# Square roots moved to ScalarE, last gathers parted, residual summed in PSUM, constants and meta rows loaded in quarters, output pairs loaded one at a time

## The edit

1. Seven roots are taken by ScalarE from PSUM in one instruction, with the scale and the epsilon (new constants `eps`) inside; the VectorE `tensor_scalar` that did `x/total + eps` before each is gone. This is done for the three frame norms, the layer norm, the group norm, the norm ahead of the experts and the final norm.
2. The selector rows: VectorE makes `eyetok * weight` once for all 32 picks ahead of the dots, and ScalarE scales row i by the Gelu value.
3. The last two gathers are parted: `u` halves for picks 30 and 31, then `v` halves, indexed by `half_of` into a view of the table by half rows.
4. The residual `hx` is summed in PSUM by a matmul with the identity, `x5_raw` is read from PSUM, and ScalarE makes `hx_own`.
5. The second block's constants load in four quarters behind tiles 13, 15, 17 and 19; the meta rows are added in four quarters behind tiles 36, 42, 48 and 54 of the feed-forward layer.
6. `out + 1`, `out + 2` and the pair after them wait only for the pair before them to land; the wait for the fourth `carry_sum` is gone.
7. The decays: `exp` takes the rate as its scale, `e_prev` is read from a shifted `cum`, `e_end` is gone (`kappa_end` and `beta_end` are made with `chunk_decay`), and ScalarE forms `k_mix`.

```diff
+                if t in (13, 15, 17, 19):
+                    quarter = slice((t - 13) // 2 * N_SECOND // 4, ((t - 13) // 2 + 1) * N_SECOND // 4)
+                    sp.dma_start(second_sb[:, quarter], second[:, quarter]).then_inc(second_loaded, 16)
-                if t == 14:
-                    sp.dma_start(second_sb, second).then_inc(second_loaded, 16)
...
-                if o == O["out"] + 1:
-                    sp.wait_ge(carry_sum, 4)
+                if o in (O["out"] + 1, O["out"] + 2):
+                    behind_own(o - 1)
                 if own_before(o) == O["branch"]:
+                    behind_own(o - 1)
                     sp.wait_ge(tm_sum, 8)
...
-            pool.dma_start(hx[:, :, N_META:FRAME], meta_t[:, :, N_META:FRAME], accum_op=ALU.add).then_inc(meta_added, 16)
+            for q in range(4):
+                pool.wait_ge(tiles_used, B_FFN + 36 + 6 * q)
+                pool.dma_start(hx[:, 2 * q:2 * q + 2, N_META:FRAME], meta_t[:, 2 * q:2 * q + 2, N_META:FRAME],
+                               accum_op=ALU.add).then_inc(meta_added, 16)
...
+            for n in range(PARTED):                      # PARTED = PICKS - 2
                 if n in (0, 8, 16):
                     pool.wait_ge(experts_known, n // 8 + 1)
                 if n >= SLOTS:
                     pool.wait_ge(values_used, n - SLOTS + 1)
+                gather(n, None, n % SLOTS)
+            pool.wait_ge(experts_known, 4)
+            for n in range(PARTED, PICKS):
+                pool.wait_ge(values_used, n - SLOTS + 1)
+                gather(n, 0, n % SLOTS)
+            for n in range(PARTED, PICKS):
+                pool.wait_ge(values_used, parted_slot(n) + PICKS - SLOTS + 1)
+                gather(n, 1, parted_slot(n))
...
+            pe.matmul(psum[:, 7, 0:2 * P], const("ident"), hx[:, :, OWN:T2].rearrange("p (j h) t -> p h j t", h=2), start=True, stop=False,
+                      skip_group_check=True)
...
-            turn_rows(out_rows, 7, 0, 2).then_inc(rows_turned, 1)
+            for h in range(2):
+                mm = pe.matmul(psum[:, 7, h * P:(h + 1) * P], out_rows[:, h * P:(h + 1) * P], const("ident"), start=False, stop=True,
+                               skip_group_check=True)
...
-                dve.wait_ge(norm_sums, sums_done(n))
-                dve.tensor_scalar(rms[:, 0:width], psum[:, bank, 0:width], 1.0 / total, eps,
-                                  ALU.mult, ALU.add).then_inc(norm_mean, 1)
                 dve.wait_ge(norm_root, n + 1)
                 step(dve.reciprocal(rms[:, 0:width], rms[:, 0:width]))
...
-            dve.tensor_scalar(gn_sd, by_head(psum[:, 5, 0:4 * TO]), 1.0 / HD, GN_EPS, ALU.mult, ALU.add).then_inc(gn_formed, 1)
...
-            dve.tensor_tensor(by_chunk(hx_own), psum[:, 7, 0:2 * P]..., by_chunk(hx[:, :, own]), ALU.add).then_inc(hx_ready, 1)
-            dve.tensor_tensor(x5_raw, hx_own, colv("ffn2")..., ALU.mult).then_inc(hx_ready, 1)
+            dve.tensor_tensor(x5_raw..., psum[:, 7, 0:2 * P]..., colv("ffn2")..., ALU.mult).then_inc(hx_ready, 1)
...
+            dve.tensor_tensor(sel_rows, const("eyetok").unsqueeze(1).to_broadcast([P, PICKS, TO]),
+                              weight.unsqueeze(2).to_broadcast([P, PICKS, TO]), ALU.mult).then_inc(pick_shift, 1)
...
-                if j >= 1:
-                    weigh(j - 1)
-            weigh(PICKS - 1)
...
-            dve.tensor_scalar(final_root[:, 0:1], psum[:, 5, 0:1], 1.0 / D, EPS, ALU.mult, ALU.add).then_inc(norm_mean, 1)
...
-                act.wait_ge(norm_mean, n + 1)
-                act.activation(rms[:, 0:width], rms[:, 0:width], ACT.Sqrt).then_inc(norm_root, 1)
+                act.wait_ge(norm_sums, sums_done(n))
+                act.activation(rms[:, 0:width], psum[:, bank, 0:width], ACT.Sqrt, scale=1.0 / D,
+                               bias=colv("eps", 0, 1)).then_inc(norm_root, 1)
...
             for i in range(PICKS):
                 act.wait_ge(dots_done, i + 1)
                 act.activation(acts[:, i:i + 1], dots[:, i:i + 1], ACT.Gelu, scale=rms_tok).then_inc(acts_done, 1)
+                act.wait_ge(acts_done, i + 1)
+                act.activation(sel_rows[:, i, :], sel_rows[:, i, :], ACT.Copy, scale=acts[:, i:i + 1]).then_inc(sel_ready, 1)
```

More of the change, by code:

```diff
@@ L377, in bass_transformer_pair @@
         e_neg = room(4, T2)
-        e_end = room(4, T2)
+        k_mix = room(4, T2)
         e_cum = room(4, TO)
@@ L387, in bass_transformer_pair @@
         stay = tm[:, 0, 0:14]
+        k_stay = tm[:, 0, 14:18]
         G_L, G_LT, G_MT, G_L2, G_L2T, G_QT, G_RT = range(7)
@@ L464, in bass_transformer_pair @@
         chosen = room(2, PICKS)
+        PARTED = PICKS - 2
+        parted_slot = lambda n: n - PARTED
         expert_of = room(PICKS).bitcast(U32)
+        half_of = room(2, PICKS - PARTED).bitcast(U32)
         soft = room(2, GH)
@@ L500, in bass_transformer_pair @@
         up_ready = sem("up_ready")
+        K_MIXED, G_UP = 9, 13
         kk_product = sem("kk_product")
@@ L533, in bass_transformer_pair @@
         cv_formed = sem("cv_formed")
-        CV_DIFF, CV_VARIANCE, CV_SCALED = 1, 2, 3
+        CV_DIFF, CV_SCALED = 1, 2
         cv_act = sem("cv_act")
@@ L537, in bass_transformer_pair @@
         gn_formed = sem("gn_formed")
-        GN_DIFF, GN_SQUARES, GN_VARIANCE, GN_ROOT = 1, 2, 3, 4
+        GN_DIFF, GN_SQUARES, GN_ROOT = 1, 2, 3
         gn_sum = sem("gn_sum")
@@ L543, in bass_transformer_pair @@
         hx_ready = sem("hx_ready")
-        HX_READY, X5_READY = 1, 2
+        X5_READY = 1
         rms_tok_ready = sem("rms_tok_ready")
@@ L657, in own_wait, with value_wait @@
             return own_slots[s]
+        def value_wait(eng, n):
+            if n >= PARTED:
+                eng.wait_ge(row_landed[parted_slot(n)], 16 * (PICKS // SLOTS + 1))
+            else:
+                eng.wait_ge(row_landed[n % SLOTS], 16 * (n // SLOTS + 1))
+            return row_ring[:, n % SLOTS, D:2 * D]
         def row_wait(eng, n):
@@ L722, in _, with behind_own @@
                 load_tile(w2_in, B_IN2 + t, t)
+            def behind_own(o):
+                s, turn = own_place[o]
+                sp.wait_ge(own_landed[s], 16 * turn)
             def load_homed(n):
@@ L777, in _ @@
             pool.wait_ge(feats_ready, 2)
-            pool.wait_ge(cexp_ready, 5)
+            pool.wait_ge(cexp_ready, 3)
             pool.memset(state[:, :, 0, :], 0.0).then_inc(state_ready, 1)
@@ L799, in _, with gather @@
                         conv_multiply(m)
-            for n in range(PICKS):
+            by_half = expert_uv.rearrange("e (h d) -> (e h) d", h=2)
+            def gather(n, half, signal):
+                if half is None:
+                    dst, table, index = row_ring[:, n % SLOTS, :], expert_uv, expert_of[:, n:n + 1]
+                else:
+                    dst, table = row_ring[:, n % SLOTS, half * D:(half + 1) * D], by_half
+                    index = half_of[:, half, n - PARTED:n - PARTED + 1]
+                pool.indirect_dma_start(dst, None, table, bass.IndirectOffsetOnAxis(ap=index, axis=0)).then_inc(row_landed[signal], 16)
+            for n in range(PARTED):
                 if n in (0, 8, 16):
@@ L1151, in _ @@
                 if t == 3:
-                    pe.wait_ge(norm_mean, 3)
+                    pe.wait_ge(norm_root, 3)
                 project_raw(slot, psum[:, t, 0:TX], TX, 0).then_inc(tiles_used, 1)
@@ L1247, in low_rank @@
                 if n == 0:
-                    pe.wait_ge(second_loaded, 16)
+                    pe.wait_ge(second_loaded, 64)
                 pe.wait_ge(lowrank_ready, (1, 1, 2)[n])
@@ L1265, in _ @@
             pe.wait_ge(kk_formed, KK_SQUARES)
-            pe.wait_ge(up_ready, 12)
+            pe.wait_ge(up_ready, G_UP)
             for m in range(4):
@@ L1572, in _ @@
             second_products(1, 0)
-            pe.wait_ge(cv_formed, CV_VARIANCE)
+            pe.wait_ge(cv_act, CV_ROOT)
             own_gates(1)
@@ L1696, in _ @@
                 pe.wait_ge(sel_ready, i + 1)
-                row = row_wait(pe, i)[:, D:2 * D]
+                row = value_wait(pe, i)
                 for j, q in quarters:
@@ L2018, in _ @@
             split_low(dve, B_FFN + 2)
-            norm_scale(2, TX, 3)
+            norm_scale(2, TX)
             dve.sem_inc(ffn_conv_g, 2)
@@ L2096, in _ @@
             low(2)
-            norm_scale(4, T2, 3)
+            norm_scale(4, T2)
             norm_pair(0, hx, T2, "mix2")
@@ L2133, in _ @@
             low(8)
[L2134 to L2138, removed]
             shift(F_V, zv[:, 0, :], 8)
+            dve.wait_ge(up_ready, K_MIXED)
+            step(dve.tensor_tensor(k_new, k_mix, k_z, ALU.mult))
             dve.wait_ge(kk_product, KK_SUM)
@@ L2147, in _ @@
             shift(F_V + 2, zv[:, 2, :], 10)
-            dve.wait_ge(cexp_ready, 4)
-            dve.tensor_tensor(kappa_end, k_new, e_end, ALU.mult).then_inc(kappa_ready, 1)
+            dve.wait_ge(cexp_ready, 3)
```

(65 more changed lines are left out.)

40 lines of the change are left out of this document (14 added, 26 removed).

## The program it belongs to

```python
def rmsnorm(x, g):
    y = x * lax.rsqrt(jnp.mean(x * x, axis=-1, keepdims=True) + RMS_EPS)
    return y * g

def second_block(x, meta_tokens, ...):
    h = jnp.concatenate([meta, x], axis=1)                 # x: output of the first block
    z = rmsnorm(h, g_mix) @ w_in
    conv_val, conv_gate, rwkv_in, gate_logits = jnp.split(z, IN_SPLITS, axis=-1)
    y_a = conformer_conv(conv_val, conv_gate, ...)         # a layer norm in it
    y_b = rwkv7_mix(rwkv_in, mu_shift, w0, w_up, ...)      # decay = exp(-exp(-0.5) * sigmoid(..)), group norm
    gate_a, gate_b = jnp.split(jax.nn.sigmoid(gate_logits), 2, axis=-1)
    h = h + (gate_a * y_a + gate_b * y_b) @ w_o
    h = h + peer_ffn(rmsnorm(h, g_ffn), w_q, sub_keys, expert_u, expert_v)
    return rmsnorm(h, g_final)[:, N_META:]

def peer_ffn(x, ...):
    # per token: 8 heads x 16 picks e, softmax gate
    act = gelu(einsum('td,ted->te', x, expert_u[e]))
    return einsum('te,ted->td', gate * act, expert_v[e])
```

## Where the time went without the edit

| | us |
|---|---|
| median of 3 runs | 670.04 (669.61 to 676.07) |
| profiled execution, its own time | 670.6 |
| its span, slowest core (core 5) | 669.0 |
| spans of the 8 cores | 655.8 to 669.0 |
| PE busy | 545.1 (81%) |
| DVE busy | 430.9 (64%) |
| ACT busy | 285.0 (43%) |
| POOL busy | 71.6 (11%) |
| mean granted TensorE clock, core 5 | 0.887 |

### Its profile

How to read it: one execution, slowest core, us unless ns; L and a number is a source line. 1 busy time by engine, 2 the same in 40 slices (tenths; PEclk the granted TensorE clock), 3 DMA queues, 4 the chain that set the end, 5 groups by cost and what they waited for, 6 DMA issues and landing times.

```text
span 669.0 us, 13634 instructions; the slowest of 8 cores (655.8 to 669.0 us)
## 1 busy us (share of the span) xinstructions
PE 545.1 (81%) x4975; PEld 456.1 (68%) x4975; DVE 430.9 (64%) x826; ACT 285.0 (43%) x528; POOL 71.6 (11%) x50
## 2 busy tenths in 40 slices
PE   6999999999897999999997899899988680333333
PEld 6997998869797999999986777698876350000000
DVE  3768865748785888888886777565364237544453
ACT  5556474647444555555565565432431011200101
POOL 0000000001000000000000000542020004345420
PEclk8999999999998999999997899999999595555555
DMA  7798724553685777656661244850929936999994
GB/s 200 218 306 211 181 87 127 150 165 70 181 214 174 234 238 228 187 190 189 190 190 64 63 129 173 264 192 30 273 93 307 334 114 194 332 336 338 342 334 143
DMA packets 30401, 133.50 MB, mean 200 GB/s; under 512 B 3312, under 2 KB 5872, under 8 KB 22656
## 3 DMA queue, kind: packets, MB, share of 16 engines
q1 hardware_dynamic: 24656, 98.09, 48.1%
q0 software_dynamic: 5680, 34.54, 16.0%
HBM read 132.49 MB, written 0.13 MB: 198 GB/s over the span
## 4 chain that ended last, share of the span: by engine, by line
PE 60%; DMA 18%; DVE 12%; issue 6%; ACT 3%; DVEq 0%; POOL 0%; ACTq 0%; SPq 0%; POOLq 0%
PE psum L836 17%; DMA big<-expert_uv,big 11%; PE psum L894 7%; PE psum L878 7%; PE psum L1346 5%; PE psum L1193 4%; PE psum L1140 3%; DMA ring<-w_ffn 3%; DMA ring<-w_in 2%; DVE w_lo L615 2%; PE psum L1429 2%; PE psum L850 1%; ACT w_hi L601 1%; PE psum L860 1%; PE psum L926 1%
## 5 line engine op out<-in xcount | busy, mean ns | idle before, releaser
L615 DVE TENSOR_TENSOR w_lo<-ring,w_hi 128x1024 fp32r<-128x1024 f32 x107 | 130.7, 1221 | 31.5 <-ACT w_hi L601 30.8
L601 ACT ACTIVATE w_hi<-ring 128x1024 fp32r<-128x1024 f32 x107 | 112.8, 1057 | 62.1 <-DVE big L2033 24.4
L836 PE MATMUL psum<-x_hi,w_hi 128*128 128x256 f32 (+1 forms) x368 | 105.9, 288 | 7.5 <-DVE w_lo L615 4.8
L836 PE MATMUL psum<-x_lo,w_hi 128*128 128x256 f32 (+1 forms) x368 | 105.2, 286 | 0.0
L836 PE MATMUL psum<-x_hi,w_lo 128*128 128x256 f32 (+1 forms) x368 | 105.1, 286 | 0.0
L1699 PE MATMUL psum<-big 128*32 128x256 f32 x256 | 34.4, 631 | 77.8 <-DVE big L2443 77.8
L1699 PEld LDWEIGHTS psum<-big 128*32 128x32 f32 x256 | 7.6, 142 | 104.0 <-issue 104.0
L836 PEld LDWEIGHTS psum<-x_hi,w_hi 128*128 128x128 f32 x368 | 70.9, 193 | 10.5 <-issue 9.7
L836 PEld LDWEIGHTS psum<-x_lo,w_hi 128*128 128x128 f32 x368 | 70.6, 192 | 0.7
L836 PEld LDWEIGHTS psum<-x_hi,w_lo 128*128 128x128 f32 x368 | 70.9, 193 | 0.0
L2451 DVE SCALAR_TENSOR_TENSOR big<-big 128x1024 f32<-128x1024 f32 x32 | 39.2, 1227 | 48.2 <-DMA big<-expert_uv,big 48.0
(11 more groups left out here) (376 smaller groups left out, 1043.6 us busy)
## 6 DMA issues: line engine op xcount, KB each, us to landing
ring<-w_ffn SPq DMA_DIRECT2D x66, 512.0 KB, 4.4
ring<-w_in SPq DMA_DIRECT2D x33, 512.0 KB, 4.4
own_late<-w_own SPq DMA_DIRECT2D x14, 1024.0 KB, 12.6
big<-w_own SPq DMA_DIRECT2D x13, 1024.0 KB, 8.6
big<-w_cmp SPq DMA_DIRECT2D x8, 512.0 KB, 7.9
ring<-w_out SPq DMA_DIRECT2D x8, 512.0 KB, 4.1
big<-w_rg SPq DMA_DIRECT2D x8, 320.0 KB, 5.4
hx<-x_t SPq DMA_DIRECT2D x2, 512.0 KB, 7.6
```

The source lines that it names most:

```text
L601: act.activation(w_hi[:, n % RING, :], ring[:, n % RING, :], ACT.Copy).then_inc(high_ready, 1)
L615: eng.tensor_tensor(w_lo[:, n % RING, :], ring[:, n % RING, :], w_hi[:, n % RING, :].bitcast(F32), ALU.subtract).then_inc(low_ready2 if n ...
L836: mm = pe.matmul(dst, w[:, slot, k * P:(k + 1) * P], x[:, k, t0:t0 + width], start=(n == 0), stop=(n == 3 * len(chunks) - 1))
```

## On the chip

The kernel now needs 1.4% less time.

The changed kernel takes 662.47 us (median of 7 runs) against 670.25 us before (7 runs). The medians are 7.8 us apart. The ratio is 0.9856, with a 95% interval from 0.9814 to 0.9898, which is 9.7 us less (6.8 to 12.5 us). The forecast was 662.0 us.

What follows compares the result with a forecast made beforehand. TensorE was taken as the bound from about 206 to 346 us, the gathers from 577 us on. The terms -4.0 - 0.6 - 1.0 - 2.5 - 0.3 + 0.5 = -7.9 us gave 662.0 us, range 656.5 to 667.5.

Steps and rivals of the forecast that it cites:

- the start of the feed-forward layer gives 4.0 us: Feed-forward start: the change removes two waits for a weight tile, 6.57 and 10.26 us; 4.0 us gained, as VectorE's convolution remains.
- the frame norm's root: Frame norm: it loses 0.43 us on VectorE; with the second block's norm a gain of 0.6 us was taken.
- The ceiling: TensorE-bound stretch: it can gain no more than TensorE's idle time, 1.05 + 0.80 + 1.25 + 2.83 = 5.9 us.
- one core's rows stand for the time: Whole kernel: waits and idle times from one core's profile rows priced every stage, with no separate term for other cores.
- quarters inside the TensorE-bound stretch are hidden: From about 206 to 346 us: constants and meta rows, given back in quarters, should be hidden, so no cost was added.
- group norm and residual give 1.0 us: Second block: group norm loses 0.30 us and most of a hand-over, residual 0.44 us plus a hand-over; 1.0 us together.
- the tail gives 2.5 us: End of gathers: the last 1 MB row no longer has dot, Gelu and selector behind it; 2.5 us gained, landing unchanged.
- the final root 0.3 us: Final norm at the kernel's end: its changed root saves 0.3 us.
- the work ahead of the dots costs 0.5 us: Before the gathers: selector rows made ahead of the dots, and half indices, delay the first slot's release by about 0.5 us.
- decays and output pairs give 0: Second block: decays and k_mix are hidden by the 6.93 us conv pair wait; the chain never waits for output pairs; 0.

## Looking back

### Why the total was right, and which steps were not

The total is right: forecast 662.0 us, measured 662.47 us. (The forecast gain of 7.9 us taken from 670.04 us is 662.1 us.) Two of its steps were wrong, and one cause was missing.

**The main cause of the outcome.** The gain of 9.7 us has three parts, each shown by a run. (1) The two bulk loads at the start of the feed-forward layer, 896 KB of meta rows added by a DMA and 774 KB of constants, held the ring of weight tiles: with both put back whole into the changed kernel the ratio to the kernel before was 0.991 instead of 0.9856, which is 3.6 us, and the last 48 matmuls of the layer started 2.3 us later on the mean core (335.4 instead of 333.1 us). (2) The old tail of the gathers, whole rows and selectors made behind each Gelu: with it put back the ratio was 0.9925, 4.6 us by the ratios and 2 us per core by the traces. (3) The matmul that starts the residual's sum in PSUM. It fills a pause of TensorE, and TensorE's granted clock is then back at 1.00 (2.4 GHz) for the output rows where it stood at 0.50 (1.2 GHz): the same matmul as useless work in the kernel before made the mean core 2.6 us faster (662.4 to 659.8 us), 1.5 us of it between the branch rows and the first gather, and the output rows 3.69 us on every core instead of 5.43 us on average. The microseconds by ratios compare kernels on different chips and are soft by 3 us; those by traces are the firmer ones. The three need not add up, since the time is that of the slowest of 8 cores.

**Step: the start of the feed-forward layer gives 4.0 us, at most TensorE's idle time of 5.9 us.** The mechanism was right: both waits for a tile left the chain, and each went with its own load (with the meta rows alone in quarters no core waited near 165 us, with the constants alone in quarters none near 193 us). The size came out right for the mean core only: the last group of the steady stretch starts 4.1 us earlier there (337.2 to 333.1 us), to which the frame norm's root belongs too. The ceiling was wrong. On the core whose rows were read the stretch ends 7.9 us earlier. Two things were left out of the 5.9 us. The rows read ended at 206.00 us, and TensorE stood idle for 0.7 us more, to 206.69 us. And the long wait also cost clock: behind 3.52 us of idle time the granted clock was 0.50 until 210 us, then 1.00. Kernel before, core 5, first matmul behind the wait, then by stretch:

```profile
206.69 0.55 PE L836 MATMUL psum<-x_hi,w_hi 128*128 128x256 f32 x1 [3.52 <-DVE w_lo L615]
...
207.00:210.00 3.00, 3.00 (x15) 3.00 (x15) 1.86 (x4) 2.37 (x3) 0.00 (x0) 0.50 0.51 175
210.00:213.00 3.00, 3.00 (x20) 2.65 (x19) 2.05 (x4) 1.10 (x3) 0.00 (x0) 1.00 0.59 175
```

The 15 matmuls from 206.69 to 210.03 us started 0.21 to 0.35 us apart, and those behind them 0.12 us apart, so they took 3.3 us where 1.8 us would have done: 1.6 us lost. The same shows in the groups of the stretch up to 212 us in the kernel before, and up to 204 us in the kernel after (busy us, mean ns of one, idle before):

```profile
L836 PE MATMUL psum<-x_hi,w_hi 128*128 128x256 f32 x64 | 18.9, 295 | 4.8 <-DVE w_lo L615 4.8
L836 PE MATMUL psum<-x_lo,w_hi 128*128 128x256 f32 x64 | 18.7, 292 | 0.0
...
L878 PE MATMUL psum<-w_hi,h_hi 128*128 128x512 f32 x18 | 5.7, 399 | 1.9 <-ACT h_hi L2681 1.9
```

```profile
L876 PE MATMUL psum<-x_lo,w_hi 128*128 128x256 f32 x64 | 18.0, 282 | 0.0
L876 PE MATMUL psum<-x_hi,w_hi 128*128 128x256 f32 x64 | 18.0, 281 | 0.9 <-DVE w_lo L621 0.9
```

The idle time fell from 6.7 us (4.8 + 1.9) to 0.9 us, which gives 5.8 us, and the clock gives 1.6 us. The last 0.5 us of the 7.9 us is not placed. A removed wait was worth more than its idle time here, because the clock fell behind it.

**Step: one core's rows stand for the time.** The slowest core before was the one that the two loads had hurt most: it waited 6.57 us and 10.26 us, while another core had only one wait, of 5.69 us, and ended its stretch 7 us earlier (333.7 against 340.7 us). The change brought the slow cores to the others, a spread of 2.5 us instead of 7.0 us. That is why the mean core and the slowest core gain different amounts.

**Step: quarters inside the TensorE-bound stretch are hidden.** Right on the core whose rows were read: the steady rhythm of the changed kernel is the same 48 matmuls in 5.68 us and 12 in 2.76 us as before, and no wait for a tile is left. It is not so on every core. With both loads quartered in the kernel before and nothing else changed, four of 8 cores still waited 5.1 to 6.9 us for a tile, most of them at other places, though they did not end the stretch later than the rest. In that kernel the time stayed (ratio 0.9995). The stretch gained 2.0 us on the mean core, and 1.3 us of them were lost again between branch rows and first gather, at the low clock. Beside the rest the same edit is worth more. That the low clock explains this difference is argued, not shown.

**Step: group norm and residual give 1.0 us, by their removed instructions.** The size of what was forecast is about right: on core 5 TensorE's pause ahead of the branch rows fell from 3.2 to 2.6 us, and the time from the end of the output rows to the rows after them from 2.3 to 2.1 us, 0.9 us together. But this is where the missing cause sits. The forecast took the residual's matmul for a free replacement of a 0.44 us addition. It is worth more through what it does to the clock: in the kernel before, where nothing reads its sum, 2.6 us on the mean core. My second guess, that the shorter group norm chain brings the clock back, was wrong too: with its root put back into the changed kernel the output rows stayed at 3.69 us on all cores, and with the root alone changed in the kernel before they stayed at 5.05 to 6.57 us (ratio 0.9995). What the root is worth in the changed kernel is open: with it put back the mean core took 655.2 us, and with the old order of the output pairs put back instead, on the same chip, 653.3 us. The Trainium skill, "TensorE: Matmul & The Clock Gate", section "What's actually happening", says that the array's clock is gated by how busy it has been; the run with the spare matmul agrees, with 1.15 us of work in the pause and a clock of 1.00 instead of 0.50 when the output rows start. In the kernel before two transposes (0.67 us) were all that TensorE did in that pause; no run here sets a transpose against a matmul.

**Step: the tail gives 2.5 us, the final root 0.3 us, and the work ahead of the dots costs 0.5 us.** Right. From last landing to the last row's sum it is 1.3 us instead of 3.8 us, from the first gather to the last landing 104.0 us instead of 103.5 us. From the last row's sum to the end of the chain it is 2.2 us instead of 2.4 us.

**Step: decays and output pairs give 0.** For the decays the wait for the conv pair is still there (7.17 us), which hides whatever lies before it. For the pairs the run with the old wait for the carries restored has the ratio 0.9854 against 0.9856, from two chips, so a cost or gain of some us cannot be ruled out.

**So the total was right partly by luck.** The sum had nothing for the clock, neither the 1.5 us between branch rows and first gather nor the 1.6 us behind the long wait for a tile, and it took one core's rows for the time of the slowest of 8. What made up for these is not shown. The match within 0.5 us is of the medians (7.8 us apart); by the ratio the gain is 9.7 us, 1.8 us above the forecast.

### What to carry to other kernels

Price a change on the mean of the cores and on the slowest, not on the profiled core alone: a bulk load that collides with a ring hurts each core by a different amount (here waits of 5.7 us on one core and of 6.6 and 10.3 us on another), and the profiled core is the slowest. Look at the granted clock beside every pause of TensorE, short or long: where it stands at 0.50 into a group of matmuls, the pause costs more than its idle time, and a useful or even useless matmul in it can be worth more than an instruction saved. Judge a part of a change by taking it out of the finished kernel as well as by trying it alone, and time the finished kernel on the same chip; here the quartered loads measured nothing alone, and in company 3.6 us by ratios from two chips and 2.3 us by the traces.

### What the hardware showed that was not expected

Adding 1.15 us of TensorE work that nobody reads made the mean core 2.6 us faster (662.4 to 659.8 us). The output rows behind it ran at a granted clock of 1.00, where without it they started at 0.50: 64 matmuls in 3.69 us instead of up to 6.47 us. A wait for one weight tile in the middle of dense matmuls left TensorE idle for 3.52 us, and the granted clock behind it was 0.50 for 3.3 us, which cost 1.6 us more. With an accumulating DMA of 896 KB, which took 12.4 us from issue to landing, the DMA share of a core stood at 1.04, and the chain waited 6.57 us for one of the 512 KB tiles, which land in 4.4 us in the median; with that DMA alone quartered and moved, no core's chain waited for a tile near 165 us.
